# One block from the mix to the projections, and the last stage inside the expert block, in a one-layer decoder step

**Profile.** The page is one execution under the profiler, slowest core; times in us unless marked ns, Lnnn a source line. Parts: engine busy times, 40 slices in busy tenths (PEclk is TensorE's granted clock), DMA queues, the critical chain, the costliest instruction groups (busy, mean ns, idle before and its releaser), DMA issues. The chain is left out here.

```text
span 1743.4 us, 26471 instructions
## 1 busy us (share of the span) xinstructions
PE 1499.2 (86%) x8953; PEld 1326.3 (76%) x8954; DVE 943.1 (54%) x1030; ACT 784.1 (45%) x1005; POOL 377.9 (22%) x399
## 2 busy tenths in 40 slices
PE   5899999999846369999699449999999999999950
PEld 5898998999845269999588238888888888888830
DVE  4325216313453532131433658888886576679827
ACT  4228218218411131121311317878786566577813
POOL 0450270170330000000000343323232222222210
PEclk9999999999968779999899669999999999999975
DMA  6211321311235352111575229999997797699829
GB/s 196 68 59 46 95 68 38 116 48 63 85 102 152 50 182 67 61 43 49 161 259 183 64 77 332 365 370 380 384 384 274 291 339 251 259 366 373 316 104 352
DMA packets 175250, 325.71 MB, mean 187 GB/s; under 512 B 18015, under 2 KB 75233, under 8 KB 174665
## 3 DMA queue, kind: packets, MB, share of 16 engines
q1 hardware_dynamic: 164152, 306.36, 50.5%
q0 software_dynamic: 11024, 18.34, 2.9%
HBM read 298.16 MB, written 47.86 MB: 198 GB/s over the span
## 5 line engine op out<-in xcount | busy, mean ns | idle before, releaser
L1998 DVE TENSOR_TENSOR expert_lo<-expert_raw,expert_hi 128x2048 fp32r<-128x2048 f32 x186 | 417.2, 2294 | 80.7 <-ACT expert_hi L1849 80.7
L1849 ACT CAST expert_hi<-expert_raw 128x2048 fp32r<-128x2048 f32 x192 | 355.1, 1909 | 33.9 <-issue 17.0
L708 PE MATMUL psum<-w_hi,h_T_hi 128*128 128x256 f32 (+1 forms) x792 | 230.2, 291 | 4.3 <-DVE w_lo L564 2.4
L2089 PE MATMUL psum<-expert_hi,block_T_hi 128*128 128x512 f32 x576 | 228.1, 396 | 2.3 <-DVE block_T_lo L2011 2.3
L2089 PE MATMUL psum<-expert_hi,block_T_lo 128*128 128x512 f32 x576 | 225.0, 391 | 0.0
L2089 PE MATMUL psum<-expert_lo,block_T_hi 128*128 128x512 f32 x576 | 224.5, 390 | 0.0
L708 PE MATMUL psum<-w_hi,h_T_lo 128*128 128x256 f32 (+1 forms) x792 | 223.4, 282 | 0.0
L708 PE MATMUL psum<-w_lo,h_T_hi 128*128 128x256 f32 (+1 forms) x792 | 223.4, 282 | 0.0
L708 PEld LDWEIGHTS psum<-w_hi,h_T_hi 128*128 128x128 f32 (+1 forms) x792 | 141.3, 178 | 11.8 <-issue 6.4
L708 PEld LDWEIGHTS psum<-w_lo,h_T_hi 128*128 128x128 f32 (+1 forms) x792 | 141.4, 179 | 2.7
L708 PEld LDWEIGHTS psum<-w_hi,h_T_lo 128*128 128x128 f32 (+1 forms) x792 | 141.2, 178 | 2.9
(11 more groups left out here) (268 smaller groups left out, 2769.5 us busy)
## 6 DMA issues: line engine op xcount, KB each, us to landing
expert_raw<-in_w_gate_dram SPq DMA_DIRECT2D x64, 1024.0 KB, 8.9
expert_raw<-in_w_up_dram SPq DMA_DIRECT2D x64, 1024.0 KB, 7.1
expert_raw<-in_w_down_dram SPq DMA_DIRECT2D x64, 1024.0 KB, 8.4
w_raw<-in_w_in_dram SPq DMA_DIRECT2D x21, 1024.0 KB, 5.5
merged_T<-merged_T SPq DMA_DIRECT2D x8, 516.0 KB, 2.6
x_in<-in_x_prompt_dram SPq DMA_DIRECT2D x8, 512.0 KB, 4.9
cached_kv<-in_cache_kv_g_dram SPq DMA_DIRECT2D x2, 2048.0 KB, 8.3
w_raw<-in_w_o_dram SPq DMA_DIRECT2D x4, 1024.0 KB, 5.6
```

The source lines that it names most:

```text
L708: m = nc.tensor.matmul(dst, st, mv, start=(k == 0 and n == 0), stop=(k == KD - 1 and n == 2))
L1849: nc.scalar.copy(weh[:, u], wraw[:, SLOT[u]]).then_inc(s_uh[m], 1)
L1998: nc.vector.tensor_tensor(wel[:, u], wraw[:, SLOT[u]], weh[:, u].bitcast(F32), ALU.subtract).then_inc(s_ul[m], 1)
L2089: m = nc.tensor.matmul(bank(m_), x_, w_, start=(u == 0 and k == 0 and i == 0), stop=(u == 1 and k == 3 and i == 2))
```

**Starting point.**

- median of three runs: 1748.6 us
- the profiled execution's own time: 1745.17 us
- its span in the trace: 1743.4 us
- input projections, prompt attention: 0 to 456.7 us
- mix: 456.7 to 503.3 us
- sample attention, combine: 503.3 to 614.1 us
- projections: 614.1 to 836.1 us
- w_o, router: 836.1 to 978.4 us
- routing tables: 978.4 to 1036.3 us
- experts: 1036.3 to 1688.2 us
- last scatter, last stage: 1688.2 to 1743.4 us
- TensorE, VectorE, ScalarE, GpSimd busy: 86%, 54%, 45%, 22% of the span

**Task.**

```
h = RMSNorm(x);  z = h @ w_in + b_in        # u, v, q, k, v_att, gate_a (1024), gate_b (1024)
s_a = u * (tril(W_s[group]) @ v_chunk + b)  # chunks of 128 rows, 8 channel groups
o_b = attention of 3 head groups (dilated windows), combined by their softmax denominators
x = x + (sigmoid(gate_a) * (s_a @ w_a_proj) + sigmoid(gate_b) * (o_b @ w_b_proj)) @ w_o
x = x + experts(RMSNorm(x))                 # 32 SwiGLU experts, top 1 of 4 groups, then top 2 of its 8
y = RMSNorm_final(x)
```

**Change tried.**

- Mix, sample attention, combine and projections are one block. All 48 gate steps run in it ahead of the projections: 3 first, 1 after the transposes of w_spatial, 1 behind each tile of the mix, then before, within and after each sample group (2 or 3, 1 and 2), two behind each further combine, 6 at the end. All logits go to SBUF by ScalarE and to DRAM by DMAs from ScalarE's queue (16 of 516 KB), and are loaded back by SP for the projections, two units at a time. Sigmoids are done in place.
- The projections' products use all eight PSUM banks. s_a is split in two halves after the combine instead of tile by tile. Records are loaded from POOL's queue.
- Merged rows stay in SBUF: no stores, no loads. w_o is loaded and split during projection units 1, 2, 4 and 6. The w_o block starts with the split of the first tile. It loads four expert halves; the two others come at the start of the expert block.
- The last stage stands in the expert block. SP loads all nine tiles of x before it, waits for the last scatter, and loads expert rows tile by tile, the tile of 8 rows first. TensorE sums tiles 1, 3 and 5 with the identity and two diagonal matrices of gates (made by ScalarE) as stationary operands; VectorE sums the other six.

The diff, cut to its core:

```diff
+        MIX_FIRST, MIX_AFTER_T = range(0, 3), 3
+        MIX_STEP = [4 + t for t in range(NT)]
+        PRE = [range(12, 14), range(17, 20), range(23, 26)]
+        BETWEEN = [14, 20, 26]
+        POST = [range(15, 17), range(21, 23), range(27, 29)] + [range(29 + 2 * i, 31 + 2 * i) for i in range(5)] + \
+               [range(39, 42)]
+        LAST = range(42, NGS)
...
+        def gate_logits(act, steps):
+            for s in steps:
+                f, j = s // NTC, s % NTC
+                act.wait_ge(s_gt, s + 1)
+                if j == 0 and f >= 2:
+                    act.wait_ge(s_glo[f % 2], 16 * (f // 2))
+                nc.scalar.copy(glo[:, f % 2, j * TC:(j + 1) * TC], gate_bank(s)).then_inc(s_gl, 1)
+                if j == NTC - 1:
+                    act.wait_ge(s_gl, s + 1)
+                    nc.scalar.dma_start(gl_d[f], glo[:, f % 2]).then_inc(s_glo[f % 2], 16)
...
+        def wo_at(u):
+            return {1: 0, 2: 1, 4: 2, 6: 3}.get(u)
...
+                def load_logits(u, n):                      # SP
+                    if u >= 2:
+                        sp.wait_ge(s_gp, 6 * (u - 2) + NTC * (n + 1))
+                    sp.dma_start(gl[u % 2][:, n], gl_d[2 * u + n]).then_inc(s_gli[u % 2][n], 16)
...
+                for u in range(NU):
+                    if u + 1 < NU:
+                        sp.wait_ge(s_abl, u + 1)
+                        load_unit(sp, u + 1)
+                        load_logits(u + 1, 0)
+                        load_logits(u + 1, 1)
+                    if u in (3, 5):
+                        load_wo(2 + (u - 3) // 2)
...
+                def load_records(t):                        # POOL
+                    if t >= 2:
+                        pool.wait_ge(s_oc, t - 1)
+                    pool.dma_start(cmb[:, t % 2], att_d[:, t * P:(t + 1) * P, :].rearrange("g t c -> t g c")) \
+                        .then_inc(s_cm[t % 2], 16)
...
                 for t in range(TILES):                      # TensorE, sample groups and combine
-                    if t < len(ATT_STEPS):
-                        early_gates(pe, ATT_STEPS[t])
                     if t < NG:
                         g, nk = t, CACHED[t]
+                        gates(pe, PRE[t])
                         pe.wait_ge(s_ss, g + 1)
...
+                        gates(pe, [BETWEEN[t]])
                         pe.wait_ge(s_sex, g + 1)
...
+                    gates(pe, POST[t])
                     r = rows(t)
                     pe.wait_ge(s_oc, t + 1)
...
+                gates(pe, LAST)
+                pe.wait_ge(s_sal, 2)
+                pe.wait_ge(s_us, NG)
                 for s, (u, n, j) in enumerate(GS):
                     tok, col = slice(j * TC, (j + 1) * TC), slice(n * P, (n + 1) * P)
-                    if s >= EARLY:
-                        pe.wait_ge(s_wl, NC1 + u + 1)
-                        pe.wait_ge(s_sg, s - 1)
-                        gate_product(s, bank(s % 2)[:, 0:TC])
                     pe.wait_ge(s_abl, u + 1)
-                    if s >= 2:
-                        pe.wait_ge(s_gp, s - 1)
+                    if s == 5:
+                        pe.wait_ge(s_ol, TILES)
+                    if s == 6:
+                        pe.wait_ge(s_gl, NGS)
+                    if s >= 8:
+                        pe.wait_ge(s_gp, s - 7)
...
-                    nc.scalar.copy(mth[:, t % 2, :, 0:r], mtr[:, t % 2, :, 0:r]).then_inc(s_mth, 1)
+                    nc.scalar.copy(mth[:, t % 2, :, 0:r], mrg[:, :, token_cols(t)]).then_inc(s_mth, 1)
...
+                last2 = sp.value_load(nblk[0:1, 1:2], min_val=NE - 2, max_val=NBMAX - 2)
+                sp.wait_ge(s_yo, 16 * last2 + 32)
+                for t in ORDER:
+                    r = rows(t)
+                    sp.dma_start(y1[0:r, t, :], ys_d[t * P:t * P + r]).then_inc(s_fi[t], 16)
+                    sp.dma_start(y2[0:r, t, :], ys_d[TOK + t * P:TOK + t * P + r]).then_inc(s_fi[t], 16)
...
+                pe.wait_ge(s_dg, 2 * len(BY_PE))            # TensorE, BY_PE = [1, 3, 5]
+                for n, t in enumerate(BY_PE):
+                    pe.wait_ge(s_fx[t], 16)
+                    pe.wait_ge(s_fi[t], 32)
+                    if n >= 2:
+                        pe.wait_ge(s_fo, ORDER.index(BY_PE[n - 2]) + 1)
+                    for half in range(2):
+                        cols = slice(512 * half, 512 * half + 512)
+                        dst = bank(2 * (n % 2) + half)
+                        nc.tensor.matmul(dst, ident[:], x_row(t)[:, cols], start=True, stop=False)
+                        nc.tensor.matmul(dst, dg[:, n, 0, :], y1[:, t, cols], start=False, stop=False)
+                        m = nc.tensor.matmul(dst, dg[:, n, 1, :], y2[:, t, cols], start=False, stop=True)
+                    m.then_inc(s_fp, 1)
```

More of the change, by code:

```diff
@@ L828, in build @@
[L828 to L855, removed]
@@ new lines, in load_gate_chunk, with gate_bank, gates @@
+        def load_gate_chunk(sp, u):
+            c = NC1 + u
+            sp.wait_ge(s_wl, c - 1)
+            sp.dma_start(raw[:, c % 2], w_in_v[:, :, CHUNKS[c][2]:CHUNKS[c][2] + CW]).then_inc(s_w[c % 2], 16)
+        def gate_bank(s):
+            return bank((2, 3)[s % 2] if s < 12 else (5, 7)[s % 2])[:, 0:TC]
+        def gates(pe, steps):
+            for s in steps:
+                u, n, j = GS[s]
+                c, tok, col = NC1 + u, slice(j * TC, (j + 1) * TC), slice(n * P, (n + 1) * P)
+                pe.wait_ge(s_wl, c + 1)
+                if s >= 2:
+                    pe.wait_ge(s_gl, s - 1)
+                for k in range(KD):
+                    for i, (w_, x_) in enumerate(((wh, hh), (wh, hl), (wl, hh))):
+                        m = nc.tensor.matmul(gate_bank(s), w_[:, c % 2, k, col], x_[:, k, tok],
+                                             start=(k == 0 and i == 0), stop=(k == KD - 1 and i == 2))
+                m.then_inc(s_gt, 1)
@@ L1214, in _ @@
             @block.tensor
             def _(pe):
+                gates(pe, MIX_FIRST)
+                pe.wait_ge(s_mc, 16 * 8)
+                for g in range(8):
+                    m = nc.tensor.transpose(bank(6 + g // 4)[:, (g % 4) * P:(g % 4 + 1) * P], wsp[:, g, :], ident[:])
+                    if g % 4 == 3:
+                        m.then_inc(s_wsT, 1)
+                gates(pe, [MIX_AFTER_T])
+                pe.wait_ge(s_wsm, 2)
+                for t in range(NT):
+                    pe.wait_ge(s_vn, t + 1)
+                    if t >= 2:
+                        pe.wait_ge(s_sa, t - 1)
+                    for g in range(8):
+                        dst = bank(t % 2)[64 * (g % 2):64 * (g % 2) + 64, (g // 2) * P:(g // 2 + 1) * P]
+                        m = nc.tensor.matmul(dst, va[:, t, g * 64:(g + 1) * 64], wsT[:, g, :], start=True, stop=True)
+                    m.then_inc(s_mx, 1)
+                    gates(pe, [MIX_STEP[t]])
@@ L1659, in build @@
         tab = r7("slot_table", [P, 2 * NBMAX], I32)
-        r6 = Region(r7.at, rc_at)
+        NPRE = 6
+        ORDER = [NT] + list(range(NT))
+        BY_PE = [1, 3, 5]
+        BY_DVE = [t for t in ORDER if t not in BY_PE]
+        r6 = Region(r7.at, wraw_at)
         gmx = r6("group_max", [P, TILES])
@@ L1767, in load @@
                         load_half(sp, u, e)
+                for u in range(4, UN):
+                    load_half(sp, u, 0)
                 load(1, range(UN))
```

836 lines of the change are left out of this document (380 added, 456 removed).

**After the run.** Faster: a run takes 7.1% less time than it did.

The changed kernel takes 1621.33 us (median of 4 runs, 1620.94 to 1624.93); the kernel before takes 1747.66 us in the same comparison (4 runs). The ratio is 0.9293, 95% interval 0.928 to 0.9305. The profiled execution took 1620.94 us, with a span of 1619.1 us, 124.3 us shorter than before.

A forecast was written before the change was run, and what follows sets the result against it. TensorE alone was taken to bound the projections, and something other than TensorE the mix and sample attention. Terms -98.4 - 8.2 - 10.5 = -117.1 us on 1745.2 gave 1628, plus 3.4 to the median: 1631; range 1618 to 1658.

The forecast's parts named there:

- The floor of the joined block: Mix, attention, gates and projections: TensorE's packed work, added up at full clock, takes 276.3 us.
- Waits in the block: Joined block: 5 us of TensorE waits added to its work, since gate steps cover the old waits.
- VectorE's tail and the barrier: End of joined block: VectorE's last product and sum take 1.9 us, then 1.8 us for the barrier.
- No packing: Rival, joined block: the sample chain's waits stay, 33.0 + 7.4 - 5 us more, 1666 us; chance 0.02.
- Fed too slowly: Rival, projections: logits and weights load late, four short units cost 3.8 us each, 15 in all, 1646 us; chance 0.15.
- Records late: Rival, combine: attention records arrive every 8.7 us against 8.0 of cover, some 4 us over five tiles, 1635 us; chance 0.05.
- Half the clock in the block: Rival, joined block: packed work is granted 1.2 GHz, doubling the 276.3 us, 1907 us; chance 0.02.
- w_o start: Start of w_o stage to first sum: two splits and 48 matmuls take 16.0 us, a gain of 8.2 us.
- Routing and experts: Between the w_o stage's first sum and the last stage: 0 change, as TensorE's expert work is untouched.
- The last stage: Final sums of expert rows: earlier loads and three tiles summed by TensorE gain 10.5 us.
- The block's end: Ahead of the last stage: waiting for the scatter itself instead of a block end starts loads 6.3 us earlier.
- Cold sums throughout: Rival, last stage: TensorE stays at 1.2 GHz, sums take 10.9 us, tail at +3.6 instead of -10.5, 1645 us; chance 0.13.

The follow-up runs named there:

- e1: Changed kernel with only the earlier 8 gate steps beside sample attention and combine, the other 28 behind the last combine: 1687.4 us against 1621.3.
- e5: Changed kernel with one gate step instead of two behind the fourth to eighth combine, five moved ahead of the projections: 1633.16 us against 1621.3.
- e4: Changed kernel with the projections' products using two PSUM banks in turn instead of eight: 1632.57 us against 1621.3.
- e11: Changed kernel with attention records loaded from SyncE's queue instead of GpSimd's: 1629.12 us against 1622.8 for a repetition.
- e7: Changed kernel plus matmuls with unread results in TensorE's pauses ahead of w_o and the last stage's sums: 1619.85 us against 1621.3.
- e3: Changed kernel with the last stage in a block of its own again, behind a barrier: 1628.65 us against 1621.3.
- e10: Changed kernel plus unread matmuls in four TensorE pauses (w_o, slot table, first gather, last sums), TensorE summing tiles 2, 4, 6: 1616.98 us against 1622.8.
- e8: Changed kernel with e7's unread matmuls and TensorE summing four tiles (1, 3, 5, 7) instead of three: 1620.48 us against 1621.3.

**Why the prediction was right, step by step.**

- *The floor of the joined block* (276.3 us): right. TensorE's projections ended at 733.6, 276.9 us after 456.7, waits included.
- *Waits in the block* (5 us): mis-sized. They came to 1.7 us, since the cover is larger than I gave it credit for. VectorE's tail and the barrier took 2.9 us, not 3.7. With a floor that was 1 us lower they make up most of the 5.6 us by which the w_o stage began earlier than forecast (the forecast's own terms end at 741.7, set down as 742). That gates cover the waits is shown by e1; that one step is too few where the records are late, by e5. "No packing" was priced at 35 us; with as many gate steps as before it costs 66, because I had left out the half clock (13.5 us) and counted two of the waits: those two came to 40.8 us, two more to 9.5.
- *Fed too slowly*: did not come. A unit's two loads landed in 4.1 and 4.6 us, and in the projections ScalarE waited 0.2 us in all for a load of logits. e4 shows another unevenness, of VectorE: with two banks 10.5 us are lost in the block, with waits for VectorE alone. Eight banks hide that; what they would hide of late loads no run shows.
- *Records late*: one load is late in the changed kernel as well (VectorE waits 6.46 us for it), not each tile's as the rival had it. Two gate steps keep that from TensorE, and one does not (e5: 7.28 us). The step of the forecast that was wrong is the queue: I costed the move to GpSimd's queue at nothing or a loss. It is a gain of 6 us beside leaving the loads on SyncE's queue (e11), since there the late load waits in order behind loads of weights. The 2.6 us that I added for GpSimd's queue, taken from small stores, did not show on these loads (medians of 7.6 against 8.0 us). The Trainium skill (SBUF — State Buffer, the box on the "DVE blocks DMA" trap) lets a GpSimd DMA wait while VectorE runs certain two-port operations; these landing times show no such wait, and no run here tells whether VectorE's operations beside the loads are of that kind.
- *Half the clock in the block*: the reverse. It stands at 1.00, which is part of the gain.
- *w_o start* (16.0 us): right, 15.57. TensorE's cold start was 4.3 us, not 3.3; e7 takes it away and gains 2.0.
- *Routing and experts* (0): +0.1, and that is luck. From the first sum of the w_o stage to the first expert product the changed kernel took 170.0 us (171.7 before), from there to the last block's copy 653.7 (651.9 before). TensorE's work is the same; the second group of router products and the slot table's took longer before (9.6 against 8.1 us together), and the first expert products ran cold for longer after (5.3 against 2.7 us).
- *The last stage*: right. The block's end was priced at 6.3 us; the first load comes 6.4 earlier, and e3 gives it back. VectorE's last scaling ended 35.2 us after the first load, 35.5 in the forecast, and it waited 3.31 us for the first sum. *Cold sums throughout* did not come: the clock was up some 3 us after TensorE came in, and a pair of passes then took 0.86 us.
- The forecast of 1631 also added 3.4 us, by which the profiled execution of before lay below its median. The changed kernel's lies 0.4 us below. These 3.0 us and 7.2 us of the trace are the whole difference, 10.2 us (9.7 from the rounded 1631).

**What to carry to other kernels.**

Work of one engine that depends on nothing nearby is worth most between the links of a chain that makes this engine wait: 22 gate steps cost 66 us more behind the chain than inside it, waits and clock together. Count the cover per wait, not in sum: two steps a tile hid everything, one step lost 12 us, and of its 8.4 us of waits 7.3 stood at the one tile whose records came late. When an in-order queue feeds two chains, look at what stands ahead of a load, issued or still moving, before asking which queue is faster; and look at the load that is waited for, not at the median.

**What the runs showed of the hardware that was not expected.**

How long TensorE stayed at 1.2 GHz after a pause was not the same from start to start. The first expert products ran cold for 2.7 us in the kernel before (from 1036.30), 5.3 us in the changed kernel (922.03 to 927.29, above), 3.1 us in its repetition (from 923.68), and not at all in e10. The first product at full pace, TensorE's timeline in the kernel before and then in the repetition:

```profile
1036.30 0.77 PE L2089 MATMUL psum<-expert_hi,block_T_hi 128*128 128x512 f32 x1 [1.49 <-DVE block_T_lo L2011]
...
1038.99 0.46 PE L2089 MATMUL psum<-expert_hi,block_T_hi 128*128 128x512 f32 x1
```

```profile
923.68 0.77 PE L2133 MATMUL psum<-expert_hi,block_T_hi 128*128 128x512 f32 x1 [1.49 <-DVE block_T_lo L2035]
...
926.80 0.45 PE L2133 MATMUL psum<-expert_lo,block_T_hi 128*128 128x512 f32 x1
```

The 16 router products took 1.95 to 3.38 us behind the same pause of 2.0 us (changed kernel, e8). Cold stretches of 0 to 5.3 us cost half their length, up to 2.6 us (an estimate, from the paces of 0.43 and 0.23 us a product): about as much as the last edits tried here.
